# The triangular inverse of a chunked recurrence in two 64-column blocks, with the next chunk's preparation moved between its levels

**Trace summary.** The page is one execution under the profiler, slowest core; times in us unless marked ns, Lnnn a source line. Parts: engine busy times, 40 slices in busy tenths (PEclk is TensorE's granted clock), DMA queues, the critical chain, the costliest instruction groups (busy, mean ns, idle before and its releaser), DMA issues. The chain is left out here.

```text
span 1542.6 us, 34025 instructions; the slowest of 8 cores (1527.4 to 1542.6 us)
## 1 busy us (share of the span) xinstructions
PE 1336.7 (87%) x14149; PEld 1213.4 (79%) x14149; DVE 999.8 (65%) x1987; ACT 670.7 (43%) x1268; POOL 408.2 (26%) x315
## 2 busy tenths in 40 slices
PE   6899999999968888888888888888887779899996
PEld 5889999999857767767767676776666659799996
DVE  4566455689147778777777777777766337677742
ACT  4201110133236656655666556566425215454531
POOL 1100000067312343433233434333343420200001
PEclk9999999999979999999999999999987759899998
DMA  5512321247320000000000000010000047265640
GB/s 166 167 61 98 112 69 52 75 128 199 99 84 13 12 24 24 24 24 24 24 9 17 24 24 24 24 36 18 23 8 1 8 133 233 83 207 181 210 167 29
DMA packets 81447, 113.33 MB, mean 73 GB/s; under 512 B 13520, under 2 KB 64976, under 8 KB 81296
## 3 DMA queue, kind: packets, MB, share of 16 engines
q1 hardware_dynamic: 81296, 111.16, 23.5%
HBM read 92.53 MB, written 18.61 MB: 72 GB/s over the span
## 5 line engine op out<-in xcount | busy, mean ns | idle before, releaser
L1145 DVE TENSOR_TENSOR b_x<-b_pB,f_space 128x512 f16<-128x512 f32 (+1 forms) x246 | 157.6, 672 | 60.8 <-PE b_pB L1507 60.2
L63 PE MATMUL a_pp<-a_xh,a_wh 128*128 128x280 f32 (+1 forms) x512 | 163.0, 318 | 5.9 <-DVE a_raw L457 4.3
L64 PE MATMUL a_pp<-a_xl,a_wh 128*128 128x280 f32 (+1 forms) x512 | 161.2, 315 | 0.0
L65 PE MATMUL a_pp<-a_xh,a_wl 128*128 128x280 f32 (+1 forms) x512 | 161.1, 315 | 0.0
L1767 DVE TENSOR_TENSOR c_wl<-k_masked,c_wh 128x1024 fp32r<-128x1024 f32 (+1 forms) x76 | 99.3, 1308 | 41.3 <-ACT c_wh L1724 39.3
L1507 PE MATMUL b_pB<-b_t,b_ph 128*128 128x128 f16 (+1 forms) x984 | 95.1, 220 | 35.5 <-DVE b_x L1145 11.1
L1724 ACT ACTIVATE c_wh<-k_masked 128x1024 fp32r<-128x1024 f32 (+1 forms) x76 | 85.6, 1128 | 80.9 <-PE c_pb L65 33.0
L63 PE MATMUL a_pp<-f_xh,a_wh 128*128 128x384 f32 (+1 forms) x312 | 102.8, 330 | 20.1 <-DVE a_wl L228 19.8
L1507 PEld LDWEIGHTS b_pB<-b_t,b_ph 128*128 128x128 f16 (+1 forms) x984 | 59.6, 97 | 66.3 <-ACT b_t L973 28.0
L973 ACT ACTIVATE b_t<-b_pA 128x512 f16<-128x512 f32 (+1 forms) x147 | 80.8, 549 | 60.7 <-PE b_pA L1519 57.3
L63 PEld LDWEIGHTS a_pp<-a_xh,a_wh 128*128 128x128 f32 x512 | 99.0, 193 | 7.4 <-POOL a_wl L228 4.8
(11 more groups left out here) (326 smaller groups left out, 3940.0 us busy)
## 6 DMA issues: line engine op xcount, KB each, us to landing
k_masked<-in_w_ffn_in SPq DMA_DIRECT2D x44, 512.0 KB, 3.4
a_wraw<-in_w_in SPq DMA_DIRECT2D x38, 512.0 KB, 4.8
f_space<-s_fm SPq DMA_DIRECT2D x14, 832.0 KB, 5.1
k_masked<-in_w_ffn_out SPq DMA_DIRECT2D x16, 704.0 KB, 4.4
s_fm<-a_out SPq DMA_DIRECT2D x52, 192.0 KB, 1.9
f_space<-in_xT SPq DMA_DIRECT2D x16, 384.0 KB, 6.9
s_fm<-a_out SPq DMA_DIRECT2D x33, 128.0 KB, 1.8
k_masked<-in_w_branch SPq DMA_DIRECT2D x8, 512.0 KB, 5.5
```

The source lines that it names most:

```text
L63: pe.matmul(out, lhs[0], rhs[0], start=first, stop=False)
L64: pe.matmul(out, lhs[0], rhs[1], start=False, stop=False)
L65: return pe.matmul(out, lhs[1], rhs[0], start=False, stop=last)
L1145: dve.tensor_tensor(x16[0:n, hs, 0:n], bank(pB, g % 2, n), lb, ALU.mult).then_inc(S["xm"], 1)
```

**Old kernel.**

| | before |
|---|---|
| time, median of 3 runs (us) | 1549.28 (1547.3 to 1551.0) |
| profiled execution: its time is the slowest core's; its span (us) | 1542.6 |
| span of the cores (us) | 1527.4 to 1542.6 |
| PE / PEld / DVE / ACT / POOL busy, share of the span | 87% / 79% / 65% / 43% / 26% |
| 700 to 800 us: PE, DVE, ACT, POOL busy (us of 100) | 84.82, 73.36, 62.22, 34.79 |
| 700 to 800 us: mean granted clock of TensorE, share of full speed | 0.98 |
| 1100 to 1150, 1150 to 1200, 1200 to 1250 us: granted clock | 0.90, 0.78, 0.67 |

**Computes.**

```python
def _wkv_recurrence(s0, r, w, k, v, kk, a):
    def step(s, inp):
        r_t, w_t, k_t, v_t, kk_t, a_t = inp
        sa = jnp.einsum('bhvk,bhk->bhv', s, -kk_t)
        s = (s * w_t[:, :, None, :]
             + sa[..., None] * (kk_t * a_t)[:, :, None, :]
             + v_t[..., None] * k_t[:, :, None, :])
        return s, jnp.einsum('bhvk,bhk->bhv', s, r_t)
    s_final, o = lax.scan(step, s0, xs)
```

**Patch.** The state-only turns and the others invert two 64x64 diagonal blocks for each head side by side, in five levels and not six; the block off the diagonal is kept as it is (`off`) and is used when the previous turn's solve is made in two steps, `solve_first` on the top 64 rows, `pass_on` and `solve_rest` on the lower 64. A level's product and its transpose lie in one PSUM bank and one ScalarE copy takes both. The tiles of the levels are 64 columns wide. In the state-only turns the solve, the transposes, `states` and the next turn's head stand between the groups of the levels (`between`), the correction of a turn's inverse and its last addition stand in the next turn, and eight `keep_clock` products are issued where six were. Two steps of the keys' scaling are written as other operations, and one ScalarE pass is left out.

```diff
--- before.py
+++ after.py
...
-        ph, pl = m.sb("ph", [P, H, P], F16), m.sb("pl", [P, H, P], F16)
-        t16, tt16, x16 = (m.sb(x, [P, H, P], F16) for x in ("t16", "tt16", "x16"))
+        ph, pl, x16 = (m.sb(x, [P, H, HB], F16) for x in ("ph", "pl", "x16"))
+        t16 = m.sb("t16", [P, 3, 2, 4, HB], F16)
-        tt = m.sb("tt", [P, 2, H, P])
+        tt = m.sb("tt", [P, 2, H, HB])
+        off = m.sb("off", [P, 2, H, HB])
...
+        blocks = lambda n: (top, low) if n == P else (slice(0, n),)
+        level_bank = lambda g: (pB[:, 0], pB[:, 1], pA[:, 0])[g]
+        key_bank = lambda g: (pC[:, 0], pC[:, 1], pA[:, 1])[g]
...
-        levels = lambda n: range(6) if n == P else range(2)
+        levels = lambda n: range(5) if n == P else range(2)
...
@@ ScalarE, one turn @@
                     for l in levels(n):
                         for g in range(3):
+                            w = width(n)
                             act.wait_ge(S["tp"], done(lix(t, l, g)))
-                            src, dst = product(t, l, g, n)
-                            act.activation(dst, src, ACT.Copy).then_inc(S["tc"], 1)
-                            if g in ACT_TTC:
-                                act.wait_ge(S["tpt"], done(lix(t, l, g)))
-                                src, dst = transposed(t, l, g, n)
-                                act.activation(dst, src, ACT.Copy).then_inc(S["ttc"], 1)
+                            act.activation(t16[0:n, g, :, :, 0:w], pair(g)[0:n, :, :, 0:w], ACT.Copy).then_inc(S["tc"], 1)
+                            if calm(t):
+                                between(t, u, q, l, g)
...
+            def between(t, u, q, l, g):
+                if not full(t):
+                    if (l, g) == (0, 2):
+                        keep_keys(t, u, P)
+                    if (l, g) == (1, 0) and q >= 0:
+                        take(q, low, 0, "lu", "xs2")
+                    if (l, g) == (1, 1):
+                        keep_rows(t, u, P)
+                if (l, g) == (1, 2):
+                    head_in(t + 1)
+                if (l, g) == (2, 2):
+                    head_decay(t + 1)
+                if (l, g) == (4, 0):
+                    exponentials(t + 1)
...
@@ VectorE, one turn @@
+                    if two:
+                        for g in range(3):
+                            inverse(q, g, n2)
+                    if not ahead(t):
+                        scaled_rows(t, u, n)
+                elif n:
+                    for g in range(3):
+                        masked_rows(t, g)
+                        high_part(t, g, n)
...
+            def between(t, u, q, l, g):
+                if not full(t):
+                    if (l, g) == (0, 0):
+                        masked_keys(t, u, 1)
+                    if (l, g) == (0, 1) and q >= 0:
+                        take(q, top, "u", "us")
+                    if (l, g) == (0, 2):
+                        masked_keys(t, u, 2)
+                    if (l, g) == (1, 2) and q >= 0:
+                        take(q, low, "u2", "us2")
+                if (l, g) == (3, 0):
+                    decays_made(t + 1)
+                if (l, g) == (3, 1) and q >= 0:
+                    take_state(q, 1 - u, P)
+                if (l, g) == (3, 2):
+                    sums_kept(t + 1)
+                if (l, g) == (4, 1):
+                    scale_state(t, u)
...
+            def masked_rows(t, g):
+                dve.wait_ge(S["ab"], done(3 * t + g))
+                dve.copy_predicated(lT[:, places(g)], halfmask, square(level_bank(g))[:, :, 0:HB]).then_inc(S["lm"], 1)
+                dve.wait_ge(S["lm"], done(3 * t + g))
...
+                dve.scalar_tensor_tensor(be[:, :, 0:n], ic[:, :, 0:n], 1.0, kn[:, :, 0:n], ALU.add, ALU.mult).then_inc(S["bt"], 1)
...
+                dve.scalar_tensor_tensor(tok(be, n), tok(be, n), -0.5, seg(em[:, u], n, 1), ALU.mult, ALU.mult).then_inc(S["be"], 1)
...
@@ TensorE, one turn @@
+                    for g in range(3):
+                        correction(q, g, n2)
...
+                elif n:
+                    pe.wait_ge(S["be"], done(t))
+                    pe.wait_ge(S["al"], done(t))
+                    for g in range(3):
+                        pe.wait_ge(S["ttf"], done(3 * q + g))
+                        masked_rows(t, u, g)
+                    pe.wait_ge(S["vts"], done(t))
+                    pe.wait_ge(S["ke"], done(t))
+                    masked_keys(t, u, 0)
+                    transposed(t, 0, n)
+                    masked_keys(t, u, 1)
+                    transposed(t, 1, n)
+                    first_product(t, 0, 0, n)
+                    if two:
+                        solve_first(q, u2, n2)
+                    transposed(t, 2, n)
+                    first_product(t, 0, 1, n)
...
                     for l in levels(n):
                         for g in range(3):
+                            second_products(t, l, g, n)
                             if g == 0:
-                                pe.wait_ge(S["xm"], done(lix(t, l, 0)))
                                 first_product(t, l, 2, n)
-                            pe.wait_ge(S["xm"], done(lix(t, l, g)))
-                            if l:
-                                ttc_wait(pe, t, l - 1, g)
-                            second_products(t, l, g, n)
-                            if g and l != levels(n)[-1]:
-                                pe.wait_ge(S["tc"], done(lix(t, l, g - 1)))
-                                pe.wait_ge(S["xm"], done(lix(t, l, 2 if g == 1 else 1)))
+                            elif l != last_level(t):
                                 first_product(t, l + 1, g - 1, n)
                             if outputs:
                                 meanwhile(q, u2, n2, l, g, n)
-                            if t < NT and (l, g) == ((3, 1) if early(t) else (5, 0)):
-                                head_sums(t + 1)
-                            if t < NT and early(t) and l == 5 and g < 2:
-                                pe.wait_ge(S["ssc"], done(t + 1))
-                                keep_clock(pD, 4 - 2 * g)
-                            if t < NT and (l, g) == (5, 2) and early(t):
-                                head_rates(t + 1)
+                            if calm(t):
+                                between(t, u, q, l, g)
+                            if t < NT and not calm(t) and (l, g) == (4, 0):
+                                key_sums(t + 1, range(RB))
+                                decay_products(t + 1, range(2))
                     for g in range(3):
-                        ttc_wait(pe, t, levels(n)[-1], g)
-                    pe.wait_ge(S["tc"], done(lix(t, levels(n)[-1], 2)))
-                    for g in range(3):
-                        if g == 2:
-                            pe.wait_ge(S["rr"], done(3 * t))
                         residual(t, g, n)
-                        if g == 0 and t < NT:
-                            if not early(t):
-                                head_rates(t + 1)
-                        if g == 1 and t < NT and early(t):
-                            head_decays(t + 1)
+                        if g == 0 and t < NT and not calm(t):
+                            rate_products(t + 1, range(RB))
                     if t < NT:
-                        if not early(t):
+                        if calm(t):
+                            keep_clock(pA[:, 1], 2)
+                            values(t + 1)
+                            keep_clock(pA[:, 1], 4)
...
+            def between(t, u, q, l, g):
+                u2 = 1 - u
+                if not full(t):
+                    if (l, g) == (0, 0):
+                        masked_keys(t, u, 2)
+                    if (l, g) == (0, 1):
+                        pe.wait_ge(S["km3"], done(3 * t + 1))
+                        turn6(lambda b: blk(pC, b), lambda b: ke[:, b], P, "ket", True)
+                    if (l, g) == (0, 2) and q >= 0:
+                        pass_on(q, u2)
+                    if (l, g) == (1, 0):
+                        pe.wait_ge(S["kets"], done(t))
+                        turn6(lambda b: blk(pC, b), lambda b: be[:, b], P, "bet", True)
+                    if (l, g) == (1, 1) and q >= 0:
+                        solve_rest(q, u2)
+                if (l, g) == (1, 2):
+                    key_sums(t + 1, range(0, 3))
+                if (l, g) == (2, 0):
+                    decay_products(t + 1, range(0, 1))
+                if (l, g) == (2, 1):
+                    decay_products(t + 1, range(1, 2))
+                if (l, g) == (2, 2) and q >= 0:
+                    states(q, u2, P, range(0, 3))
+                if (l, g) == (3, 0) and q >= 0:
+                    states(q, u2, P, range(3, RB))
+                if (l, g) == (3, 1):
+                    key_sums(t + 1, range(3, RB))
+                if (l, g) == (3, 2):
+                    head_decays(t + 1)
+                if (l, g) == (4, 0):
```

(150 more changed lines are left out.)

514 lines of the change are left out of this document (278 added, 236 removed), and 6 rows, old and new, of the table S.

**Forecast.** The prediction took the three-engine relay and an 11 us serial stretch to bound the state-only turns; 9 us less in 13.5 turns is 120 us, turns with outputs perhaps 5, giving 1424 us, range 1365 to 1490.

**Effect.** New time over old: 1.056, so slower.

The changed kernel takes 1637.76 us (median of 5 runs, 1626.79 to 1687.98) where the kernel before took 1549.28 us: 1.056 times the time, interval 1.053 to 1.060. It is slower, against the forecast of 1424 us. The run of 1687.98 us was a slow one, in which the cores of one die stood at a lower clock than the others. The profiled execution spans 1635.9 us.

What follows compares the result with a forecast made beforehand.

Steps and rivals of the forecast that it cites:

- VectorE's masked copy: State-only turns: fifteen 685 ns masked copies become fifteen of 256 columns at 430 ns, 4 us less per turn.
- ScalarE's joint copy: State-only turns: product and transpose copied as one 512-column activation of 613 ns, ten copies fewer, 6 us per turn.
- the relay between the engines: State-only turns: PE, VectorE and ScalarE wait on each other at every group; a level takes 2.2 us, before nearly 4.
- the turn at the full clock: A state-only turn was to fall from about 45 us to 33 to 37 us, taken as 36.
- 20 us of levels: State-only turns: five levels, stretched to some 20 us by about 11 us of moved TensorE work between their groups.
- the serial part: State-only turns: the stretch in which no level runs, 11 us before, put at 11 to 14 us.
- The gain: Each state-only turn was to take 9 us less.
- the sum: Whole kernel: 9 us less in 13.5 state-only turns, 120 us; turns with outputs perhaps 5 us.
- the strongest way to the other side: State-only turns: 64x64 products drop the clock to half level, turn 48 us, about 1595 us; slower had chance 0.08.

**Why the prediction missed.**

**The outcome.** The kernel became slower, 1637.8 us against 1549.3, because TensorE's granted clock fell to its half level, 1.2 GHz, in every state-only turn; it stood at 0.98 of full speed there before and at 0.69 to 0.70 after, on all cores. This is shown: with nothing changed but the products on zeros, taken from where they stood (two in the last level, six behind the residual) and 13 put where TensorE waits for VectorE, the same computation takes 1482.7 us; with the 13 put there and the eight left where they stood it takes 1513.6. Without the eight most state-only turns take 38.5 or 39.9 us, where they took 44.5 before the change and 51.2 after it.

**Right: what the operations cost.** The forecast said that VectorE's masked copy would take 430 ns and ScalarE's joint copy 613. They take 422 and 602, and the busy time of a turn is 22.8 us on VectorE and 21.0 on ScalarE. It also said that no engine is full and that the relay between the engines bounds a turn. At the full clock TensorE is busy 34.0 of 37.9 us, and at the half level 27.24 of 27.30 in one fall, so there TensorE itself is full.

**Right in kind, small in size: the turn at the full clock.** It was put at 36 us, in a range of 33 to 37, although its own terms, 20 us of levels and 11 to 14 of the serial part, add up to 31 to 34. Where the clock held and no products on zeros stood in the turn, it took 37.9 us: the levels 22.1, the rest 15.9. The gain is 6.6 us a turn and not 9; with the 13 products in the waits it is 5.3. So the gain was too large in the sum too: with the clock held up by the 13 products the kernel came to 1513.6 us with its eight and to 1482.7 without them, and not to 1424.

**Wrong: the step that failed is the clock.** The sum left it at 0.98, and a slower kernel was given a chance of 8 in 100. The forecast named the fall as the strongest way to the other side, with 64x64 products as its cause, a turn of 48 us and 1595 us in all. Size and sign were near: 51.2 us and 1638. What was wrong is the weight, and the cause. The clock of 0.98 before the change told nothing of how much it had in reserve; the profile before showed 0.90, 0.78 and 0.67 in the turns just behind. And the small products alone do not bring the clock down: with only the idle gaps filled, it stood at 0.97 to 1.00 in each 100 us of them, and eight more products on zeros among them only cost 1.8 us a turn. The fall starts at the serial stretch, where TensorE waits 1.20 us for the unit keys and 1.98 us for the scaled rows and the last additions of the inverse. The kernel before had one such wait, 2.4 us, and its clock fell too, but only in some turns, and came back after 3.5 us. A dense relay of 128x128 products follows there, which the change has taken away.

That the large products brought it back is a reading; it was not tested, since no run put large products behind an open gap. Nor do waits of this length decide alone: in the kernel without the eight, TensorE waited 1.20 and 1.37 us in two turns that follow each other, and the clock fell behind the first and held behind the second. What else decides stays open. What is shown is that after a fall the clock stayed at 0.50 for 27.3 us although PE was busy for 25.2 of them. The Trainium skill, TensorE: Matmul & The Clock Gate ("What's actually happening" and "HAM oscillation — how this bites in real kernels"), tells of the gate as two rates, 1.2 and 2.4 GHz, of which the slow one is the default that activity lifts, and of a kernel that goes cold in every wait for a DMA. The two levels and the fall behind a wait agree with the trace here; but the waits are short ones between engines, and the clock stayed low long after them.

**Not seen: the eight products on zeros.** The forecast gave them no term. They were not harmless: with all eight taken away the kernel took 1533.7 us (one run), 104 less, and the clock no longer fell in every turn. None of them stood in one of the two gaps. The last four held up the spreading of the norms: what it waits for was written by 704.93 us, and it started at 705.74. In the kernels with the eight VectorE's product for `ar` begins behind a GpSimd product and takes 2432 to 2569 ns, and in those without them it begins just ahead of it and takes 951, on the way to the key products. Why the clock fell less often without them was not tested.

**Nothing in it: the correction moved into the next turn.** With it put back the time was 1636.3 us, the same. The turn stayed at 51.2 us, as it did with four products on zeros in the first gap (1627.6 us), though the half level then lasted 3.4 us less. Neither edit made the serial stretch shorter: from the residual to the key products it is 11.37 us in the changed kernel, 11.32 with the correction put back and 11.35 with the first gap filled, because VectorE's products beside GpSimd's end it. What TensorE saved there it waited for VectorE. Why all three repeat in 51.2 us to a tenth was not tested further, nor what the correction's place is worth at the full clock.

**What to carry to other kernels.**

A change that shortens the other engines' work in a relay can also leave TensorE's clock without reserve: read the granted clock by windows inside one turn, not its mean, and look for the waits of TensorE in it. Products on zeros belong into the waits themselves, just ahead of the semaphore wait, as many as the wait is long; on the way to the next wait they may do worse than none, here 1638 us against 1534 without (one run) and 1483 in the gaps. When a part is moved out of a serial stretch and the time does not change, measure the stretch in the trace before judging the part: here it stayed at 11.3 us, since another engine ended it.

**What the runs showed of the hardware.**

- The half level has a price of about 10.6 us on a turn of 38: two neighbouring turns of one run, with the same instructions, took 48.5 us at a mean clock of 0.72 and 37.9 us at 1.00.
- Idle times of TensorE of 1.20 and 1.98 us in a turn came with a fall in every turn; a single one of 2.9 us, with the first filled, did too. But waits of 1.20 and 1.37 us came with a fall in one turn and with none in the next.
- Among the small products of the levels TensorE was busy for 10.54 of 10.60 us, and in another run for 27.24 of 27.30, at a granted clock of 0.50: busy in the record does not mean that the clock is up.
- VectorE products of 128x768 fp32 and GpSimd products of that size held each other up, and the one that began first was not slowed. VectorE's took 951 ns when it began 0.04 us ahead of GpSimd's, which then took 2.59 us; it took 2568 ns when it began 0.32 us behind, and ended 0.81 us behind GpSimd's end. A `scalar_tensor_tensor` took 946 ns with GpSimd idle and 2430 to 2575 ns beside it. The `tensor_tensor` that stood there before the change took 2315, so the change of that operation's form saved nothing.
